# Eight-core encoder step: ring weight units loaded as two half requests, with at most three requests under way

### What is the reference?

```python
x = x + 0.5 * swiglu(rmsnorm(x, ffn1_norm), ffn1_w_gate, ffn1_w_up, ffn1_w_down)   # D_MODEL 1024, D_FF 2816
h = rmsnorm(x, mix_norm)
z = h @ w_in                       # gate, conv, q, k, v and indexer columns
...                                # gated conv of width 3; rotary; indexer scores, top-k, attention
x = x + concat(conv_out, attn) @ w_out
x = x + 0.5 * swiglu(rmsnorm(x, ffn2_norm), ffn2_w_gate, ffn2_w_up, ffn2_w_down)
```

### What does the change do?

A ring unit is requested as two requests of 1024 columns each, for all 128 partitions. The requests are numbered through (two per unit) and share three semaphores in turn. Before SyncE issues request j, it waits until request j - 3 has landed. Who reads a unit waits for both of its requests. Slots, their number, the order of units and the waits for used slots stay.

```diff
+PARTS, UNDER_WAY = 2, 3
...
-        ring_in = [sem(f"ring_in{s}") for s in range(SLOTS)]
+        ring_in = [sem(f"ring_in{i}") for i in range(UNDER_WAY)]
...
+        def request_wait(eng, j):
+            eng.wait_ge(ring_in[j % UNDER_WAY], 16 * (j // UNDER_WAY + 1))
+
         def ring_wait(eng, r):
-            eng.wait_ge(ring_in[r % SLOTS], 16 * (r // SLOTS + 1))
+            for q in range(PARTS):
+                request_wait(eng, PARTS * r + q)
...
-                sp.dma_start(slot_of(r), src).then_inc(ring_in[r % SLOTS], 16)
+                for q in range(PARTS):
+                    j = PARTS * r + q
+                    if j >= UNDER_WAY:
+                        request_wait(sp, j - UNDER_WAY)
+                    w = slice(UNIT // PARTS * q, UNIT // PARTS * (q + 1))
+                    sp.dma_start(slot_of(r)[:, w], src[:, w]).then_inc(ring_in[j % UNDER_WAY], 16)
```

### What does the profiler show before the change?

The page is one execution under the profiler, slowest core; times in us unless marked ns, Lnnn a source line. Parts: engine busy times, 40 slices in busy tenths (PEclk is TensorE's granted clock), DMA queues, the critical chain, the costliest instruction groups (busy, mean ns, idle before and its releaser), DMA issues.

```text
span 553.6 us, 13245 instructions; the slowest of 8 cores (542.5 to 553.6 us)
## 1 busy us (share of the span) xinstructions
PE 533.2 (96%) x5585; PEld 482.3 (87%) x5585; DVE 381.1 (69%) x694; ACT 214.3 (39%) x433; POOL 42.1 (8%) x54
## 2 busy tenths in 40 slices
PE   6999999999999999999999999999998998889897
PEld 5887899999999999999999998877787788889897
DVE  3859997979899797979899797794599722222200
ACT  4925554445455444445455443632221520001000
POOL 0010000000000000000000000343045510000000
PEclk8999999999999999999999999999999999788888
DMA  7522533343322234343322314978499989666663
GB/s 241 186 73 78 157 115 115 115 115 107 121 72 59 103 113 115 115 114 112 115 72 61 101 40 130 291 273 259 143 311 331 345 317 317 216 230 231 229 221 112
DMA packets 19723, 90.92 MB, mean 164 GB/s; under 512 B 2896, under 2 KB 3792, under 8 KB 13648
## 3 DMA queue, kind: packets, MB, share of 16 engines
q1 hardware_dynamic: 19376, 89.99, 50.8%
q10 hardware_dynamic: 288, 0.09, 0.1%
HBM read 89.44 MB, written 0.62 MB: 163 GB/s over the span
## 4 chain that ended last, share of the span: by engine, by line
PE 85%; DVE 6%; issue 3%; DMA 2%; ACT 2%; SPq 1%; POOL 0%; ACTq 0%; POOLq 0%
PE ps L971 16%; PE ps L693 11%; PE ps L695 11%; PE ps L694 11%; PE ps L634 9%; PE ps L635 9%; PE ps L636 9%; PE ps L737 4%; DMA x<-xt 1%; DMA raw_dn<-dn 1%; DVE wl L1241 1%; PE ps L903 1%; DVE xl L1245 1%; DVE rp L1465 1%; DVE terms_l L1460 1%
## 5 line engine op out<-in xcount | busy, mean ns | idle before, releaser
L693 PE MATMUL ps<-xt_h,wh 128*128 128x256 f32 x288 | 81.5, 283 | 1.0 <-ACT snap L1023 1.0
L695 PE MATMUL ps<-xt_h,wl 128*128 128x256 f32 x288 | 81.5, 283 | 0.0
L694 PE MATMUL ps<-xt_l,wh 128*128 128x256 f32 x288 | 81.5, 283 | 0.0
L634 PE MATMUL ps<-hid,wh 128*128 128x512 f32 x176 | 68.9, 392 | 0.0
L635 PE MATMUL ps<-hid,wh 128*128 128x512 f32 x176 | 68.9, 391 | 0.0
L636 PE MATMUL ps<-hid,wl 128*128 128x512 f32 x176 | 68.5, 389 | 0.0
L693 PE MATMUL ps<-xh,wh 128*128 128x256 f32 x216 | 61.3, 284 | 0.8 <-DVE wl L1241 0.8
L695 PE MATMUL ps<-xh,wl 128*128 128x256 f32 x216 | 61.1, 283 | 0.0
L694 PE MATMUL ps<-xl,wh 128*128 128x256 f32 x216 | 61.1, 283 | 0.0
L693 PEld LDWEIGHTS ps<-xt_h,wh 128*128 128x128 f32 x288 | 55.1, 191 | 2.6 <-issue 1.3
L694 PEld LDWEIGHTS ps<-xt_l,wh 128*128 128x128 f32 x288 | 55.1, 191 | 1.3
(11 more groups left out here) (230 smaller groups left out, 978.5 us busy)
## 6 DMA issues: line engine op xcount, KB each, us to landing
raw<-gu SPq DMA_DIRECT2D x44, 512.0 KB, 5.1
ring<-gu SPq DMA_DIRECT2D x18, 1024.0 KB, 11.4
raw_dn<-dn SPq DMA_DIRECT2D x22, 512.0 KB, 6.1
ring<-dn SPq DMA_DIRECT2D x9, 1024.0 KB, 6.0
ring<-win SPq DMA_DIRECT2D x7, 1024.0 KB, 13.4
ring<-wout SPq DMA_DIRECT2D x4, 1024.0 KB, 15.2
x<-xt SPq DMA_DIRECT2D x4, 512.0 KB, 10.0
ring_x<-win SPq DMA_DIRECT2D x2, 1024.0 KB, 12.6
```

The source lines that it names most:

```text
L634: pe.matmul(out, ah, bh, start=first, stop=False)
L693: pe.matmul(out, ah, bh, start=fresh, stop=False, skip_group_check=True)
L694: pe.matmul(out, ah, bl, start=False, stop=False, skip_group_check=True)
L695: mm = pe.matmul(out, al, bh, start=False, stop=last, skip_group_check=True)
```

### How long did it take before?

| what | value |
|---|---|
| measured time, median of 3 runs | 554.55 us (550.76 to 559.12) |
| profiled execution, slowest core | span 553.6 us |
| spans of the 8 cores | 542.5 to 553.6 us |
| mean granted clock of the two dies | 0.994 and 0.975 of full speed |
| TensorE matmul busy | 533.2 us (96%) |
| VectorE busy | 381.1 us (69%) |
| ScalarE busy | 214.3 us (39%) |
| read from HBM per core | 89.44 MB |
| chain that ended last | 85% TensorE, 3% issue, 2% DMA |

### What happened to the run time?

New time over old: 1.015, so slower.

The changed kernel takes 563.17 us in the median of 5 runs (561.82 to 565.02), the kernel before 554.55 us; the ratio is 1.015, 95% interval 1.010 to 1.019. It is slower by 1.5%, where a gain of 1.5 us was forecast, and it lies above the range.

The account below looks back on a forecast made before the run. The prediction took the kernel, where the change acts, to be bound by TensorE running through the ring's weights, not by transfers. It summed 554.55 - 1.8 + 0.5 to about 553 us, with 548 to 559 holding it 8 times in 10.

Parts of the forecast that it names:

- A limit of three would move about 308 GB/s: Ring transfers: three half units under way, each landing in 5.1 us, move 308 GB/s, a little under the 320 before.
- The 4.3 us between the late units: Last eight ring units, issued over 34.24 us: one every 4.3 us needs 244 GB/s, which 308 covers.
- A loss of rate would cost nothing: Ring units loaded 20 to 50 us early: the slightly lower transfer rate costs nothing on TensorE's chain.
- The stalls of 1.26 and 2.47 us would shrink to 0.95: Stalls in the middle of a unit's matmuls: longest while DMA engines are fullest; brought to 0.95 us, they give back 1.8 us.
- Later landings in the tail would cost 0.5 us: Last ring units, issued about 8.6 us before use: the split may add up to 1 us; the sum adds 0.5.
- the added waits on TensorE under 1 us: TensorE's added wait per ring unit: should cost under 1 us in all.
- starved DMA engines, 575 us: Ring units from 394.4 us: halves landing in 7 us give 225 GB/s, ending near 575 us; slower by over 2% had 0.05.

### Why was the prediction wrong?

**The cause of the slowdown.** A unit lies in HBM as 128 rows of 2048 columns, and each half request read 1024 columns of every row: 4 KB pieces that start 8 KB apart ("strided" below), where before a request read 1 MB in one stretch. The kernel took 563.17 us in place of 554.55. Storing the halves of a unit one after the other ("packed"), and leaving two requests, 4 KB rows and the limit of three as they are, brought the kernel from a ratio of 1.015 back to 1.000 (0.996 to 1.004). Without the limit the same alteration of the layout brought it from 1.012 (1.008 to 1.016) to 1.003 (0.999 to 1.007). One request per unit with 4 KB rows out of packed halves moved 325 GB/s from 398 to 432 us, the kernel before 324, the two strided requests without the limit 298, all with the DMA engines 0.99 to 1.00 busy. The traces show it packet by packet too: in this stretch a 4 KB packet took 216 ns in the mean with strided halves and no limit (223 with the limit), and 201 and 205 ns with packed ones (199 in one request). So neither short rows, nor twice the requests, nor the second wait, nor the limit is what costs, within the 0.4 to 0.7% that the intervals leave: it is how the pieces of a request lie in HBM. The Trainium skill, "DMA: Bandwidth & Descriptors" (Latency and other measured facts), tells of copies that slow down with a large row pitch in HBM, from 512 KiB on, and advises laying tiles out contiguously. The pitch here is 8 KB, far below those, and these runs show a loss there too; what happens inside HBM no run here shows.

**How slower transfers reach the end.** The loss falls in the last stage, the matmuls of the second feed-forward block from 454 us on: 99.2 us in the mean of the cores, 90.7 before. TensorE never ran short of weights for long: waits for a landing were 0.7 us per core in the mean of this stage. What cuts its chain are stalls in the middle of a unit, about 127 matmuls apart or a whole multiple of that. From the chain of waits of the changed kernel (start us, us, what):

```profile
468.17 4.64 PE ps L981 x127
472.81 2.80 issue
```

The profile page of the kernel before has 44 instruction transfers on queue q8, 0.72 MB, thus 16.4 KB each, and TensorE has 5585 matmuls and as many weight loads; 11170 / 44 is 254 instructions, or 127 pairs, per transfer. The times agree: of the 64 pauses of over 0.5 us between two weight loads on the 8 cores of the changed kernel between 455 us and 12 us before its end, 62 ended 1.1 to 1.7 us after a q8 transfer had ended (48 of 49 in the kernel before), though these transfers come some 5 us apart. So TensorE stood waiting for its own instructions. The q8 transfers themselves took 1.04 us in the mean from 454 us on, 1.03 before, so with the change they came later and not slower. That the stalls depend on the weight transfers is shown as well: with the ring loads from unit 29 on left out, the stalls of the last stage fell from 10.1 to 1.8 us and 1920 matmuls ran in 66.60 us without a break, though as many q8 transfers came from 454 us on as before, 17 per core. The Trainium skill, "DMA: Bandwidth & Descriptors" (Queues, rings and completion order), says that each DMA engine takes turns between its queues packet by packet, and puts refills on row 14, the runtime's own. The trace has instruction transfers on queues of their own, the 44 on q8 and 15 on q14, beside the weights on q1; no row shows the turns. With strided halves and no limit the stalls were 15.4 us, and the last stage grew by 6.6 us, from 90.7 to 97.3: 5.3 us of it are stalls. With packed halves and no limit the stalls were 10.0 us and the stage 91.9 us.

**Step by step.** The forecast was 553 us: 554.55, less 1.8 for shorter stalls, plus 0.5 for the tail.

- *A limit of three would move about 308 GB/s, worked out from the 5.1 us that half a unit of the first block's weights took.* Mis-sized: half a ring unit took 6.0 us, and the stretch from 398 to 432 us moved 269 GB/s in the mean of the cores. The 5.1 us are the median of requests made mostly while the DMA engines moved about 115 GB/s, and the same untouched requests took 4.0 us in the changed kernel. These half units are cut through the columns too, but from 100 to 330 us their 4 KB packets took 206 ns in the mean, those of the ring in the changed kernel 223. With packed halves the limited kernel moved 291 GB/s. The 4.3 us between the late units were 34.24 us over eight requests; between eight there are seven gaps, of 4.8 us, which need 216 GB/s and not 244. Nothing hung on that.
- *Nothing was put down for the cut itself.* This is the missing term. The sum counts how many bytes are under way, and has nothing for pieces with gaps in place of one stretch. They carry the loss: the ratio was 1.012 with them and no limit, and 1.000 with the limit and packed halves.
- *A loss of rate would cost nothing, as units are loaded 20 to 50 us ahead.* This step failed for the strided halves. A lower rate by the limit alone did cost nothing: at 291 GB/s with packed halves the ratio was 1.000. What failed was to treat the transfers as harmless as long as they are early. Strided, the same bytes keep the DMA engines busy for longer, beside matmuls whose instructions come the same way. Core 2 from 475 to 540 us (last columns: granted clock, DMA share, GB/s), in the kernel before, with strided halves and no limit, and with the change:

```profile
475.00:540.00 65.00, 56.19 (x1574) 54.88 (x1571) 12.34 (x53) 3.94 (x15) 0.00 (x0) 1.00 0.68 234
```
```profile
475.00:540.00 65.00, 54.98 (x1465) 53.70 (x1463) 13.18 (x56) 4.33 (x17) 0.00 (x0) 0.95 0.77 225
```
```profile
475.00:540.00 65.00, 57.52 (x1351) 56.34 (x1347) 12.08 (x51) 4.04 (x15) 0.00 (x0) 0.81 0.92 255
```

  A busy share of 0.68 moved 234 GB/s before, which is 344 GB/s for an engine set fully busy; 0.77 and 0.92 moved 225 and 255, or 292 and 277.
- *The stalls of 1.26 and 2.47 us would shrink to 0.95, giving back 1.8 us.* This step failed outright for the last stage, and its term has the wrong sign. The stalls had been seen rightly as not being missing weights and as growing with transfers, but a shorter queue did not remove them: in the last stage they rose from 10.1 to 13.0 us per core, and even with packed halves the limit left them at 11.3. In the input projections, where the slowest core of the kernel before had 2.2 us of them in 3 waits, that of the changed kernel had none, and the last projection ended at 426.6 us in place of 430.1. But attention starts only when VectorE has its mask, and TensorE then stood still for it, on the slowest core of the kernel after for 2.3 us, where in the kernel before two cores waited, 0.4 us at most:

```profile
PE ps L925 <- DVE mask L1488: 2.3, 1, 2.3
```

  From the indexer's scores to attention both kernels take the same (29.4 and 29.2 us in the medians). The gain had turned into a wait.
- *Later landings in the tail would cost 0.5 us, up to 1, and the added waits on TensorE under 1 us.* Near in size: waits for landings were 0.7 us in the mean, up to 3.1 us on one core, and two waits per unit with packed halves made no difference (1.000 and 1.003).
- *The way to end slower was starved DMA engines, 575 us.* The engines moved less, but starvation was not what cost; a half request landed in 6.0 us and not 7, and the slowdown came by another way, in the stalls and the clock.

**What stays open.** In the last stage of the changed kernel 4.9 of the 8.5 us are matmuls that ran slower, at a mean granted clock of 0.897 where it was 0.948. The clock accounts for all of it by an estimate from these figures: 80.6 us x 0.948 / 0.897 are 85.2, and 85.5 were measured. Over whole executions the mean clock of the 8 cores was 0.968 to 0.976 in the runs of the change that the ratio counts and 0.986 to 0.992 in those of the kernel before beside the split without a limit, which itself had 0.978 to 0.986; with packed halves and the limit it was 0.973 to 0.993, the kernel before beside it 0.978 to 0.993. The Trainium skill, "TensorE: Matmul & The Clock Gate" (Part 1: The HAM clock gate), tells of a peak-current limit that takes the clock to 13/16; the trace agrees in the value, with stretches at 0.81 and matmul pairs 42 ns apart in place of 36.5. The last stage with packed halves and the limit had 0.969, and the one without late transfers 0.990, so the clock seems to go with the transfers. But these are single executions, and packed halves without the limit had 0.931 there and lost nothing; why strided ones with the limit should lower it no run here tells. Strided halves without a limit lost nearly as much time (1.012) at 0.945 in the last stage, so the lower clock is not needed for a loss; how the change's own loss divides between stalls and clock stays open.

### What carries over to other kernels?

Before a request is cut in two, look at what each part reads in HBM: a cut through the columns turns one stretch into pieces with gaps, and storing the parts one after the other on the host avoided that here (ratio 1.000). Transfers that are early are not free: judge them by how long the DMA engines are busy beside a TensorE that fetches its own instructions, and look for stalls that recur after a constant number of matmuls. Time won ahead of a join with another engine's chain, here VectorE's top-k, is lost again in the wait for it.

### What did the runs show of the hardware?

- Reading 4 KB pieces 8 KB apart moved 298 GB/s per core with the engines 0.99 busy, 216 ns a packet; the same pieces packed moved 321 to 325, 199 to 201 ns a packet.
- TensorE's stalls ended 1.1 to 1.7 us after a 16.4 KB instruction transfer had ended, in 62 of 64 cases.
- Requests of 64 partitions with 8 KB rows moved 221 GB/s with the engines fully busy, and cost 8.7%; an 8 KB packet took 587 ns in the mean, 402 in requests of 128 partitions. The Trainium skill, "DMA: Bandwidth & Descriptors" (The descriptor swizzle), says of a transfer of 128 partitions that DMA engines 0 to 7 write partitions 0 to 63 through the even ports and engines 8 to 15 the rest through the odd ones; that each request here met only half of the ports would fit, but no run shows ports.
- Three requests of 0.52 MB under way kept the DMA engines 0.92 busy at 291 GB/s out of packed halves, and the kernel was as fast as with the whole queue filled.
- Without transfers beside it TensorE ran 1920 matmuls in 66.60 us, 34.7 ns each, with no stall, where the slowest core of the kernel before had one of 0.5 to 2.5 us after every 127 to 512.
